# Streamed weight products of a hybrid decoder trunk: three rounded-float matmuls on a split tile replaced by four plain float32 matmuls on 32-column strips

## The chip, the cores and the metric

The kernel runs on one core of one Trainium2 chip. The metric is the device time of one execution in microseconds (us); lower is better. Matrix products run on TensorE (PE in the profile; its loads of the stationary operand are PEld), elementwise work on VectorE (DVE), ScalarE (ACT) and GpSimd (POOL), and SyncE (SP) issues nearly all transfers.

## The reference

The trunk has two layers over 272 tokens (16 meta tokens and 256 of the sequence) with a residual stream of width 1024. Everything is float32.

```python
for layer in range(DEPTH):                       # DEPTH = 2
    u = rmsnorm(h, attn_norm[layer])
    ... = jnp.split(u @ w_in[layer], offsets, axis=-1)      # 13 pieces, 7088 columns
    o_mla, o_gla, o_hgrn = three token mixers
    gates = jax.nn.sigmoid(gate_logits).reshape(B, L, 3, D_MODEL)
    mixed = (gates[:, :, 0] * (o_mla @ w_mla_o[layer]) + gates[:, :, 1] * (o_gla @ w_gla_o[layer])
             + gates[:, :, 2] * (o_hgrn @ w_hgrn_o[layer]))
    h = h + mixed @ w_out[layer]
    u = rmsnorm(h, ffn_norm[layer])
    if layer % 2 == 0:
        h = h + swiglu(u, w_ff_gate, w_ff_up, w_ff_down)    # width 2816
    else:
        h = h + moe_swiglu(u, ...)                          # top 2 of 8 experts, width 3584
```

## The kernel before

The residual stream stays in SBUF, transposed: `hT[:, m, :]` holds 128 of the 1024 features (partitions) by 272 tokens. The dense weights stream past it. A **job** is one weight tile of 128 output features, laid out in memory as `[128, 8 x 128]` (512 KB), that is eight blocks of 128 x 128, and there are 220 jobs: the input projections (`dq` ... `gate`), the output projections of the mixers (`wo`, two outputs of four blocks each), `wout`, then in layer 0 the dense feed-forward (`fg`, `fu`, `fd`), and layer 1's own. The table of jobs and the **side steps** hung between their halves (attention heads `mla`, chunked linear attention `la`) are written out by hand in `layer_jobs` and `build_schedule`; each engine runs its share of them in that order.

A job goes through four hands. SP lands the tile in `raw`, a ring of `RAW` = 6. ACT rounds it to TensorE's float32r format (`split_hi`, L728, into `hi`, a ring of 4). DVE subtracts (`split_lo`, L1039), which gives the rest, `lo`. The activations are held as such pairs too (`UH` and `UL`, `XH` and `XL` before the feed-forward, `HH` and `HL` in it, `OH` and `OL` after the mixers), each made by one ACT or DVE instruction for the high part and one DVE instruction for the low. PE then makes every **product**, one 128 x 128 block times 272 or 256 token columns, in three float32r matmuls that accumulate in one bank: high by high, high by low, low by high (L1592 to L1594):

```python
MM(ps, h, xh_, start=first, stop=False)
MM(ps, h, xl_, start=False, stop=False)
return MM(ps, l, xh_, start=False, stop=last)
```

`stream` (L1596) makes the products of half a job, and outputs alternate between banks 0 and 1. The side steps on PE are plain float32 matmuls and transposes with 128, 64 or 16 stationary columns. In layer 1 some jobs leave out the 16 meta tokens, and so have 256 columns.

Layer 1 ends in the experts: 8 items of 42 chunks of 1 MB (`chunk`, a ring of 14, L596), with 24 float32 matmuls for each chunk (L1907, L1924). Their stationary operand is 32 tokens wide; four of them follow each other on the four 32-column strips of the array, and each reads its own 256 columns of the chunk. SP issues the first chunks when the last job's tile is issued and the last `wo` is done.

Of the kernel before, what the change touches and what calls it, by code (L numbers as in the profile page):

```python
# [18 lines left out]
F32, F32R, I32 = mybir.dt.float32, mybir.dt.float32r, mybir.dt.int32  # L19
# [4 lines left out]
P = 128  # L24
# [28 lines left out]
RAW, HI, LOOK, LOOK_LO = 6, 4, 3, 2  # L53
# [157 lines left out]
def mla_steps(layer):  # L211
    out = [("ss", 0), ("vm", 0)]
    for h in range(0, HEADS, 2):
        for s in ("qk", "nrm", "sc", "rc", "pt"):
            out += [(s, h), (s, h + 1)]
        out += [("pv", h + 1)]
    return [(layer, s, i) for s, i in out + [("ot", t) for t in range(4)]]
# [27 lines left out]
def build_schedule():  # L245
# [4 lines left out]
    for layer in range(DEPTH):  # L250
# [9 lines left out]
        heads = [s for s in mla if s[1] != "ot"]  # L260
# [6 lines left out]
        for s in mla[len(heads):]:  # L267
            side.setdefault(end + s[2] // 2, []).append(s)
# [15 lines left out]
def bass_hybrid_trunk(nc, A, out):  # L284
# [7 lines left out]
    for layer, kind, i in jobs:  # L292
# [6 lines left out]
        nsilu += kind in ("q", "r", "hg", "fu")  # L299
# [12 lines left out]
    ACT_PART = {"ss", "vm", "qk", "nrm", "sc", "rc", "pt", "ot", "gz", "pre", "scan", "mul1", "mul2", "vt", "kt",  # L312
                "o"}
    DVE_PART = {"ss", "qk", "ks", "nrm", "sc", "rc", "pt", "pv", "ot", "gz", "scan", "mul1", "mul2", "mul3", "kt",
# [3 lines left out]
    MLA_NAMES = {"ss", "vm", "qk", "ks", "nrm", "sc", "rc", "pt", "pv", "ot"}  # L318
# [22 lines left out]
    with ExitStack() as ctx:  # L341
# [33 lines left out]
        landing = ExitStack()  # L375
        raw = [sb(f"raw{i}", [P, 1024], c=landing) for i in range(RAW)]
        landing.close()

        lo = [sb(f"lo{i}", [P, 1024], F32R, mix) for i in range(RAW)]
        hi = [sb(f"hi{i}", [P, 1024], F32R, mix) for i in range(HI)]  # L380
        UH = sb("UH", [P, KD, T], F32R, mix)
        UL = sb("UL", [P, KD, T], F32R, mix)
# [3 lines left out]
        OH = sb("OH", [P, 4, T], F32R, tok)  # L386
        OL = sb("OL", [P, 4, T], F32R, tok)
# [37 lines left out]
        HH = sb("HH", [P, NF, T], F32R, dense)  # L425
        HL = sb("HL", [P, NF, T], F32R, dense)
        XH = sb("XH", [P, KD, T], F32R, dense)
        XL = sb("XL", [P, KD, T], F32R, dense)
# [25 lines left out]
        late = sb("late", [P, 2924])  # L454
# [22 lines left out]
        hi_made, lo_made = sem("hi_made"), sem("lo_made")  # L477
# [4 lines left out]
        mix_done, mixed_hi = sem("mix_done"), sem("mixed_hi")  # L482
        x_hi, x_ready = sem("x_hi"), sem("x_ready")
# [11 lines left out]
        u_whole, u_hi, u_split = sem("u_whole"), sem("u_hi"), sem("u_split")  # L495
# [56 lines left out]
        def squares_of_act(phase, m):  # L552
# [3 lines left out]
        need_u = {g: n for n, g in enumerate(g for g, (_, k, i) in enumerate(jobs)  # L556
                                             if i == 0 and k in ("dq", "wout"))}
        whole_before = {0: 0, 2: 1, 3: 2}
# [157 lines left out]
        def _(act):  # L716
# [3 lines left out]
            def split_hi(g):  # L720

                layer, kind, i = jobs[g]
                n = tile_source(layer, kind, i)[1]
                n = n[0] * n[1]
                act.wait_ge(landed[g % RAW], 16 * (g // RAW + 1))
                if g >= HI:
                    act.wait_ge(stream_done, of_job[g - HI]["part"] + of_job[g - HI]["parts"])
                A_(hi[g % HI][:, 0:n], raw[g % RAW][:, 0:n], ACT.Copy).then_inc(hi_made, 1)  # L728

# [8 lines left out]
            def raw_hi(m):  # L738

                drained(act, norm_after[1] + m)  # L740
                A_(XH[:, m, :], hT[:, m, :], ACT.Copy,
                   scale=par[:, 0, PCOL["ffn"] + m:PCOL["ffn"] + m + 1]).then_inc(x_hi, 1)
# [28 lines left out]
            def evacuate(g):  # L771
# [23 lines left out]
                elif kind == "fg":  # L795
                    x = ez[:, j["silu"] % 2, c]
# [16 lines left out]

            def mixture_hi(g):

                layer, kind, i = jobs[g]
                if kind == "wo" and ORDER[i // 4] == 2:
                    for m in (2 * i, 2 * i + 1):
                        act.wait_ge(mix_done, mixed_by(layer, 0, m))
                        c = live(layer, kind)  # L820
                        A_(UH[:, m, c], mixed[:, m, c], ACT.Copy).then_inc(mixed_hi, 1)

            def mla(layer, name, i):
# [54 lines left out]
                elif name == "ot":  # L878

                    act.wait_ge(mla_dve, N(layer, "pv", 2 * i + 1, "dve"))  # L880
                    act.wait_ge(stream_done, J(layer, "wo", 11)["part"] + 2)
                    A_(OH[:, i, asks(layer):], OT[:, i, asks(layer):], ACT.Copy).then_inc(mla_act, 1)

# [59 lines left out]
            split_hi(0)  # L943
            norm(0)
            for g in range(1, LOOK):
                split_hi(g)
# [4 lines left out]
            for g in range(NG):  # L951
                if g + LOOK < NG:
                    split_hi(g + LOOK)
                if g in norm_before:
                    if g in ff_start:
                        square(phase, KD - 1)
                        raw_hi(KD - 1)
# [5 lines left out]
                for half in range(2):  # L963
                    if half == 0 and g:
                        mixture_hi(g - 1)
# [1066 lines left out]
```

## Time and profile before

| | |
|---|---|
| time, median of 3 runs | 1753.08 us (1751.44 to 1755.46) |
| span of the profiled execution | 1735.9 us |
| what lies around the span, against the median | 17.2 us |
| PE, PEld busy in the span | 1694.7 us (98%), 1414.8 us (81%) |
| DVE, ACT, POOL busy | 676.6, 579.9, 123.7 us |
| dense part, to the first expert matmul | 852.5 us |
| expert loop on PE | 852.5 to 1724.5 us |

The page has no time of its own for the profiled execution, so its span is set against the median of the runs. PE's records deserve a word: a float32 matmul leaves two records, a float32r matmul leaves one. The loop has 8 x 42 x 24 = 8064 matmuls, and the trace has 10752 + 5376 = 16128 records of them. The length of a record (about 290 ns, 379 ns) covers the pipeline and overlaps with its neighbours, so that the rate is read from one start to the next.

### The profile page before, as it was taken

How to read it: one execution, taken by the hardware profiler on the slowest of the kernel's cores; microseconds unless marked ns; L12 is line 12 of the kernel's file. 1: busy time of each engine (PE TensorE's matmuls, PEld its weight loads, DVE VectorE, ACT ScalarE, POOL GpSimd, SP SyncE). 2: the span in 40 equal slices, each digit the busy share in tenths (PEclk: the TensorE clock that was granted, in tenths of full speed). 3: DMA queues.
4: the chain of work that ended last, by engine and by line, in shares of the span. 5: the costliest groups of instructions: out<-in, count | busy, mean ns of one | idle time of the engine just before them, and what ended most of it. 6: DMA issues, size and time to landing. Idle time of an engine off the chain costs nothing.

```text
span 1735.9 us, 50787 instructions
## 1 busy us (share of the span) xinstructions
PE 1694.7 (98%) x22518; PEld 1414.8 (81%) x22518; DVE 676.6 (39%) x1309; ACT 579.9 (33%) x1190; POOL 123.7 (7%) x126
## 2 busy tenths in 40 slices
PE   8999999999998999999999999999999999999997
PEld 7999989999997999998877777777777777777754
DVE  7768687776646768777201010010100101001010
ACT  6778776543345777885300000000000000000000
POOL 0000001100010000002120201102011020110200
PEclk9999999999999999999999999999999999999999
DMA  6434334455454434335999999999999999999994
GB/s 227 134 98 134 122 110 146 158 178 175 161 176 162 137 120 135 126 130 167 419 413 419 401 419 408 411 419 402 418 409 411 419 401 415 403 403 416 386 418 192
DMA packets 89903, 485.98 MB, mean 280 GB/s; under 512 B 12684, under 2 KB 15660, under 8 KB 46416
## 3 DMA queue, kind: packets, MB, share of 16 engines
q1 hardware_dynamic: 83936, 476.12, 70.5%
q0 software_dynamic: 5616, 6.57, 1.6%
q8 instruction: 179, 2.93, 0.7%
q14 instruction: 28, 0.23, 0.0%
q10 hardware_dynamic: 144, 0.13, 0.0%
HBM read 476.65 MB, written 7.40 MB: 279 GB/s over the span
## 4 chain that ended last, share of the span: by engine, by line
PE 87%; ACT 5%; DVE 3%; DMA 2%; issue 1%; SPq 0%; POOLq 0%; POOL 0%; ACTq 0%; DVEq 0%
PE bank L1907 32%; PE bank L1924 17%; PE bank L1592 11%; PE bank L1594 10%; PE bank L1593 10%; DMA chunk<-in_w_exp 2%; ACT hi L728 1%; PE bank L1668 1%; PE bank L1708 1%; PE bank L1771 1%; PE bank L1787 1%; ACT ez L765 0%; DVE lo L1039 0%; DVE S L1346 0%; PE bank L1760 0%
## 5 line engine op out<-in xcount | busy, mean ns | idle before, releaser
L1907 PE MATMUL bank<-chunk,xt 128*32 128x256 f32 x10752 | 582.4, 379 | 1.8 <-DMA chunk<-in_w_exp 0.9
L1907 PEld LDWEIGHTS bank<-chunk,xt 128*32 128x32 f32 x10752 | 419.8, 110 | 162.5 <-DMA chunk<-in_w_exp 1.9
L1592 PE MATMUL bank<-UH,hi 128*128 128x272 f32 (+1 forms) x1024 | 309.4, 302 | 8.9 <-DVE UL L1052 5.6
L1594 PE MATMUL bank<-UH,lo 128*128 128x272 f32 (+1 forms) x1024 | 295.3, 288 | 0.0
L1593 PE MATMUL bank<-UL,hi 128*128 128x272 f32 (+1 forms) x1024 | 294.2, 287 | 0.0
L1924 PE MATMUL bank<-chunk,turned_hs 128*32 128x256 f32 x5376 | 291.7, 379 | 0.0
L1541 DVE TENSOR_TENSOR hs<-sg,bank 128x512 f32<-128x512 f32 x24 | 16.5, 688 | 693.5 <-PE bank L1907 693.5
L1039 DVE TENSOR_TENSOR lo<-raw,hi 128x1024 fp32r<-128x1024 f32 (+1 forms) x220 | 265.7, 1213 | 42.2 <-ACT hi L728 41.8
L1924 PEld LDWEIGHTS bank<-chunk,turned_hs 128*32 128x32 f32 x5376 | 208.3, 110 | 81.7
L728 ACT ACTIVATE hi<-raw 128x1024 fp32r<-128x1024 f32 (+1 forms) x220 | 229.5, 1044 | 107.1 <-PE bank L1594 105.5
L1592 PEld LDWEIGHTS bank<-UH,hi 128*128 128x128 f32 x1024 | 194.5, 190 | 19.5 <-issue 15.7
L1017 ACT ACTIVATE sg<-bank 128x512 f32<-128x512 f32 (+1 forms) x32 | 19.0, 595 | 553.0 <-PE bank L1907 553.0
L1593 PEld LDWEIGHTS bank<-UL,hi 128*128 128x128 f32 x1024 | 195.2, 191 | 0.3
L1594 PEld LDWEIGHTS bank<-UH,lo 128*128 128x128 f32 x1024 | 194.6, 190 | 0.0
L1024 ACT ACTIVATE ysb<-bank,pairs 128x256 f32<-128x256 f32 x24 | 9.6, 471 | 283.7 <-PE bank L1924 283.7
L1592 PE MATMUL bank<-XH,hi 128*128 128x272 f32 x352 | 102.3, 291 | 0.0
L1594 PE MATMUL bank<-XH,lo 128*128 128x272 f32 x352 | 102.0, 290 | 0.0
L1593 PE MATMUL bank<-XL,hi 128*128 128x272 f32 x352 | 101.5, 288 | 0.0
L695 POOL DMA_INDIRECT y_rows<-ysb,pairs x21 | 33.5, 1596 | 546.0 <-ACT ysb L1024 541.8
L1593 PEld LDWEIGHTS bank<-XL,hi 128*128 128x128 f32 x352 | 66.5, 189 | 0.0
L1592 PEld LDWEIGHTS bank<-XH,hi 128*128 128x128 f32 x352 | 66.4, 189 | 0.0
L1594 PEld LDWEIGHTS bank<-XH,lo 128*128 128x128 f32 x352 | 66.3, 188 | 0.0
(335 smaller groups left out, 1775.2 us busy)
## 6 DMA issues: line engine op xcount, KB each, us to landing
chunk<-in_w_exp SPq DMA_DIRECT2D x336, 1024.0 KB, 23.5
raw<-in_w_dense SPq DMA_DIRECT2D x212, 512.0 KB, 3.3
raw<-in_w_dense SPq DMA_DIRECT2D x8, 384.0 KB, 3.2
wuq<-in_w_uq SPq DMA_DIRECT2D x2, 1024.0 KB, 8.4
hT<-in_tokens SPq DMA_DIRECT2D x4, 272.0 KB, 3.5
wukv<-in_w_ukv SPq DMA_DIRECT2D x2, 512.0 KB, 9.0
y_rows<-acc SPq DMA_DIRECT2D x1, 1024.0 KB, 18.7
u_rows<-u_strips SPq DMA_DIRECT2D x1, 1024.0 KB, 19.2
```

Of the source, the lines that this page charges most:

```text
L695: pool.indirect_dma_start(y_rows[:], bass.IndirectOffsetOnAxis(rows[:, t, 0:1], 0), ysb[:, t, :], None, compute_op=ALU.add).then_inc(y_add ...
L728: A_(hi[g % HI][:, 0:n], raw[g % RAW][:, 0:n], ACT.Copy).then_inc(hi_made, 1)
L1017: A_(sg[p0:P, 0:2 * DQ], bank[0][0:n, 0:2 * DQ], ACT.Silu)
L1039: TT(lo[g % RAW][:, 0:n], raw[g % RAW][:, 0:n], hi[g % HI][:, 0:n].bitcast(F32), ALU.subtract).then_inc(lo_made, 1)
L1592: MM(ps, h, xh_, start=first, stop=False)
L1593: MM(ps, h, xl_, start=False, stop=False)
L1594: return MM(ps, l, xh_, start=False, stop=last)
L1668: ins = MM(Ma[:, 0:T], wuq[:, t, i * P:(i + 1) * P], dqT[:, t, :], start=t == 0, stop=t == 1)
L1708: ins = MM(bank[2][VDIM * q:VDIM * q + VDIM, lo_:T], vtok[:, b, c], keys[:, q, w_], start=b == 0, stop=b == 2)
L1771: ins = MM(L[:, n * P:(n + 1) * P], KE[a:b, t, c], QE[a:b, t, c], start=True, stop=True)
L1907: ins = MM(bank[b_ + t // 2][q * ROWS:(q + 1) * ROWS, t % 2 * DQ:(t % 2 + 1) * DQ], xt[:, t, kt0 + r, :], w_[:, (r * NQ + q) * DQ:(r * NQ ...
L1924: ins = MM(bank[4 + t // 2][q * ROWS:(q + 1) * ROWS, t % 2 * DQ:(t % 2 + 1) * DQ], turned_hs[:, at:at + ROWS], w_[:, (r * NQ + q) * DQ:(r ...
```

## The change

The high and low parts go. PE multiplies the landed tile itself, in plain float32, and each 128 x 128 block is taken as four blocks of 32 stationary columns, which go to the four column strips of the array and write the four quarters of the bank's partitions. What made the parts goes as well: `split_hi`, `split_lo`, the ACT and DVE instructions for `UH` ... `OL`, the side step `ot`, and the semaphores between them. One float32 tensor stands for each pair (`U`, `XF`, `H`, `OG`, and `OT` and `mixed` as they are). The ring `raw` grows from 6 to 10 tiles, in the room that the parts leave. The expert part is the same.

```diff
-RAW, HI, LOOK, LOOK_LO = 6, 4, 3, 2
+RAW = 10
...
-            def split_hi(g):
...
-                A_(hi[g % HI][:, 0:n], raw[g % RAW][:, 0:n], ACT.Copy).then_inc(hi_made, 1)
...
-                for k in range(KD):
-                    act.wait_ge(u_whole, KD * whole_before[phase] + k + 1)
-                    A_(UH[:, k, :], mixed[:, k, :], ACT.Copy).then_inc(u_hi, 1)
...
-            def split_lo(g):
...
-                TT(lo[g % RAW][:, 0:n], raw[g % RAW][:, 0:n], hi[g % HI][:, 0:n].bitcast(F32),
-                   ALU.subtract).then_inc(lo_made, 1)
...
+                for k in range(KD):
+                    STT(U[:, k, :], hT[:, k, :], gain[:, k:k + 1], rr[:], ALU.mult, ALU.mult).then_inc(u_ready, 1)
...
-                    x = ez[:, j["silu"] % 2, :]
-                    TT(x, x, ps, ALU.mult).then_inc(free, 1)
-                    drained(dve, o)
-                    st(CP(HH[:, i, :], x))
-                    st.wait()
-                    TT(HL[:, i, :], x, HH[:, i, :].bitcast(F32), ALU.subtract).then_inc(silu_done, 1)
+                    TT(H[:, i, :], ez[:, i % 2, :], ps, ALU.mult).then_inc(free, 1)
...
-            def product(ps, g, k, row, xh_, xl_, first, last, c0=0):
-
-                h, l = hi[g % HI][:, c0:c0 + P], lo[g % RAW][:, c0:c0 + P]
-                MM(ps, h, xh_, start=first, stop=False)
-                MM(ps, h, xl_, start=False, stop=False)
-                return MM(ps, l, xh_, start=False, stop=last)
+            def product(ps, g, x, first, last, c0):
+
+                for q in range(NQ):
+                    rows_ = slice(q * ROWS, (q + 1) * ROWS)
+                    ins = MM(ps[rows_], raw[g % RAW][:, c0 + q * ROWS:c0 + (q + 1) * ROWS], x, start=first, stop=last)
+                return ins
...
                 if half == 0:
-                    pe.wait_ge(hi_made, g + 1)
-                    pe.wait_ge(lo_made, g + 1)
+                    pe.wait_ge(landed[g % RAW], 16 * (g // RAW + 1))
...
-                            pe.wait_ge(mla_dve, N(layer, "ot", k, "dve"))
-                        ins = product(bank[oo % 2][:, c], g, k, k, OH[:, k, c], OL[:, k, c], k == 0, k == 3,
-                                      k * 256 + half * P)
+                            pe.wait_ge(mla_dve, N(layer, "pv", 2 * k + 1, "dve"))
+                        x = (OG if i >= 4 else OT)[:, k, c]
+                        ins = product(bank[oo % 2][:, c], g, x, k == 0, k == 3, k * 256 + half * P)
```

On PE, in layer 0's token mixers, this is a piece with one side step of an attention head (L1678 and L1681, whose lines are L1584 and L1587 in the change), before; `32x272` or `128x272` is the size of what an instruction writes:

```order
L1592 MATMUL bank<-UH,hi 128x272
L1593 MATMUL bank<-UL,hi 128x272
L1594 MATMUL bank<-UH,lo 128x272
L1678 MATMUL bank<-C,qsq 128x1 x3
L1681 MATMUL bank<-qsq,C 128x272
L1592 MATMUL bank<-UH,hi 128x272
```

And the same side step on PE in the change, with the jobs on both sides of it:

```order
L1496 MATMUL bank<-U,raw 32x272 x48
L1584 MATMUL bank<-C,qsq 128x1 x3
L1587 MATMUL bank<-qsq,C 128x272
L1496 MATMUL bank<-U,raw 32x272 x32
L1584 MATMUL bank<-C,qsq 128x1 x3
L1496 MATMUL bank<-U,raw 32x272 x48
```

The side steps stand between the same jobs; between the 128-column matmuls there were, the product's matmuls now write 32 partitions each. Counted over the whole of PE's program from the first product to the last, there are 142 such places, and neighbouring instructions differ in the class of their width (up to 32, 64, 128) 71 times before and 307 times in the change.

On ACT, in a run of gate jobs of layer 0, before (L763 to L769 are the four steps of a gate's sigmoid, L877 is the copy that the attention step `pv` waits for):

```order
L874 ACTIVATE pr<-pr,sm 16x16
L728 ACTIVATE hi<-raw 128x1024
L763 ACTIVATE mixed<-bank,guard 128x272
L765 ACTIVATE mixed<-mixed,guard 128x272
L767 ACTIVATE mixed<-mixed 128x272
L769 ACTIVATE mixed<-mixed 128x272
L728 ACTIVATE hi<-raw 128x1024
L877 ACTIVATE ptf<-bank 128x384
```

And the same piece of ACT in the change (the line numbers are those of the changed kernel):

```order
L838 ACTIVATE pr<-pr,sm 16x16
L736 ACTIVATE mixed<-bank,guard 128x272
L738 ACTIVATE mixed<-mixed,guard 128x272
L740 ACTIVATE mixed<-mixed 128x272
L742 ACTIVATE mixed<-mixed 128x272
L841 ACTIVATE ptf<-bank 128x384
```

Of each job ACT keeps the evacuation, and no instruction on the weight tile stands between it and the side steps.

## Rows read from the trace of the kernel before

**Rows 1.** The page's chain that ended last, by line

```profile
PE bank L1907 32%; PE bank L1924 17%; PE bank L1592 11%; PE bank L1594 10%; PE bank L1593 10%; DMA chunk<-in_w_exp 2%; ACT hi L728 1%; PE bank L1668 1%; PE bank L1708 1%; PE bank L1771 1%; PE bank L1787 1%; ACT ez L765 0%; DVE lo L1039 0%; DVE S L1346 0%; PE bank L1760 0%
```

**Rows 2.** Stretches: length, busy us (records) of PE, PEld, DVE, ACT, POOL; clock

```profile
310.00:460.00 150.00, 150.00 (x1189) 149.84 (x1188) 105.47 (x170) 66.89 (x90) 4.64 (x6) 1.00 0.52 172
...
538.40:545.00 6.60, 6.55 (x32) 6.43 (x33) 6.33 (x17) 2.92 (x9) 0.00 (x0) 0.61 0.02 7
...
1000.00:1700.00 700.00, 699.05 (x12952) 505.30 (x12948) 58.85 (x102) 29.80 (x70) 63.93 (x63) 1.00 1.02 410
```

**Rows 3.** Groups by line and form: the products, one L1592 record each

```profile
L1592 PE MATMUL bank<-UH,hi 128*128 128x272 f32 x704 | 214.7, 305 | 8.0 <-DVE UL L1052 5.6 <-DVE Q L1113 1.1 <-DVE O L1129 0.5
...
L1592 PE MATMUL bank<-XH,hi 128*128 128x272 f32 x352 | 102.3, 291 | 0.0
...
L1592 PE MATMUL bank<-UH,hi 128*128 128x256 f32 x320 | 94.7, 296 | 0.8 <-DVE O L1129 0.6 <-DVE UL L1180 0.3
...
L1592 PE MATMUL bank<-HH,hi 128*128 128x272 f32 x176 | 50.9, 289 | 1.4 <-DVE HL L1157 1.4
...
L1592 PE MATMUL bank<-OH,hi 128*128 128x272 f32 x96 | 28.7, 299 | 2.1 <-DVE OL L1206 1.4 <-DVE O L1129 0.7
L1592 PE MATMUL bank<-OH,hi 128*128 128x256 f32 x96 | 27.9, 291 | 2.4 <-DVE OL L1206 1.5 <-DVE O L1129 0.9
```

**Rows 4.** PE in order of time (start, us), 34 records, then 19 records

```profile
379.76 0.29 PE L1592 MATMUL bank<-XH,hi 128*128 128x272 f32 x1
...
383.92 0.29 PE L1592 MATMUL bank<-XH,hi 128*128 128x272 f32 x1
...
822.35 0.28 PE L1592 MATMUL bank<-UH,hi 128*128 128x256 f32 x1
...
824.48 0.28 PE L1592 MATMUL bank<-UH,hi 128*128 128x256 f32 x1
```

**Rows 5.** Groups by line and form: the expert loop's matmuls

```profile
L1907 PE MATMUL bank<-chunk,xt 128*32 128x256 f32 x10752 | 582.4, 379 | 1.8 <-DMA chunk<-in_w_exp 0.9 <-DVE xt L1527 0.8
...
L1924 PE MATMUL bank<-chunk,turned_hs 128*32 128x256 f32 x5376 | 291.7, 379 | 0.0
```

**Rows 6.** PE in order of time: plain float32 on the whole array

```profile
42.87 1.08 PE L1668 MATMUL bank<-dqT,wuq 128*128 128x272 f32 x4
43.78 0.62 PE L1670 MATMUL bank<-dqT,wukv 128*128 128x272 f32 x2
```

**Rows 7.** PE in order of time: where the stationary width changes

```profile
97.97 0.66 PE L1787 MATMUL bank<-S,Q 128*64 128x128 f32 x8
98.56 0.39 PE L1592 MATMUL bank<-UH,hi 128*128 128x272 f32 x1
...
271.84 0.27 PE L1696 MATMUL bank<-C,pr 128*128 128x128 f32 x1
271.95 0.27 PE L1697 MATMUL bank<-C,pr 128*128 128x128 f32 x1
272.15 0.18 PE L1699 MATMUL bank<-C,pr 16*16 16x16 f32 x1
```

**Rows 8.** PE in order of time: the first products behind a side step

```profile
181.05 0.37 PE L1592 MATMUL bank<-UH,hi 128*128 128x272 f32 x1
181.26 0.29 PE L1593 MATMUL bank<-UL,hi 128*128 128x272 f32 x1
```

**Rows 9.** Waits of PE in 20:840 (us, times, longest), first two and last of ten

```profile
PE bank L1708 <- ACT ptf L877: 4.0, 4, 1.0
PE bank L1771 <- DVE S L1346: 3.2, 4, 1.4
...
PE bank L1592 <- DVE UL L1180: 0.5, 2, 0.3
```

**Rows 10.** The page's costliest groups: the high part of the tiles

```profile
L728 ACT ACTIVATE hi<-raw 128x1024 fp32r<-128x1024 f32 (+1 forms) x220 | 229.5, 1044 | 107.1 <-PE bank L1594 105.5
```

**Rows 11.** SP in order of time: the first chunks' issue

```profile
820.23 5.83 SPq L596 DMA_DIRECT2D chunk<-in_w_exp  x10
```

More of the change, by code:

```diff
@@ L17 @@
 from concourse import mybir
-F32, F32R, I32 = mybir.dt.float32, mybir.dt.float32r, mybir.dt.int32
+F32, I32 = mybir.dt.float32, mybir.dt.int32
 ALU = mybir.AluOpType
@@ L216, in mla_steps @@
         out += [("pv", h + 1)]
-    return [(layer, s, i) for s, i in out + [("ot", t) for t in range(4)]]
+    return [(layer, s, i) for s, i in out]
 def la_steps(layer, unit):
@@ L298, in bass_hybrid_trunk @@
         ngate += kind == "gate"
-        nsilu += kind in ("q", "r", "hg", "fu")
+        nsilu += kind in ("q", "r", "hg")
         of_job.append(j)
@@ L424, in bass_hybrid_trunk @@
         dense = ExitStack()
[L425 to L428, printed above, removed]
+        H = sb("H", [P, NF, T], c=dense)
+        XF = sb("XF", [P, KD, T], c=dense)
         dense.close()
@@ L554, in squares_of_act @@
             return KD * phase - KD // 2 + m + 1 if phase else m // 2 + 1
-        need_u = {g: n for n, g in enumerate(g for g, (_, k, i) in enumerate(jobs)
-                                             if i == 0 and k in ("dq", "wout"))}
-        whole_before = {0: 0, 2: 1, 3: 2}
+        need_u = {g: n for n, g in enumerate(g for g, (_, k, i) in enumerate(jobs) if i == 0 and k == "dq")}
         ff_start = {g for g, (_, k, i) in enumerate(jobs) if i == 0 and k == "fg"}
@@ L718, in _ @@
             A_ = nc.scalar.activation
-            def split_hi(g):
[L722 to L727, printed above, removed]
-                A_(hi[g % HI][:, 0:n], raw[g % RAW][:, 0:n], ACT.Copy).then_inc(hi_made, 1)
             def square(phase, m):
@@ L812, in evacuate @@
                     sigmoid(gate_of(b, m)[:, c], ps, gate_made, (free, o // 2 + 1))
[L814 to L821, printed above, removed]
             def mla(layer, name, i):
@@ L956, in _ @@
                         square(phase, KD - 1)
-                        raw_hi(KD - 1)
+                        feed(KD - 1)
                         root(phase)
@@ L1171, in finish @@
                 if kind == "fg":
-                    x = ez[:, j["silu"] % 2, :]
+                    x = ez[:, i % 2, :]
                     dve.wait_ge(fg_silu, i + 1)
                     st(TT(x, x, rr[:], ALU.mult))
-                if kind == "wout" and layer == 0 and i < KD - 1:
-                    raw_lo(i)
-                if kind == "wo" and ORDER[i // 4] == 2:
-                    for m in (2 * i, 2 * i + 1):
-                        dve.wait_ge(mixed_hi, KD * layer + m + 1)
-                        TT(UL[:, m, c], mixed[:, m, c], UH[:, m, c].bitcast(F32), ALU.subtract).then_inc(u_ready, 1)
                 if kind == "f":
@@ L1394, in _ @@
             norm(0, gains[0])
-            for g in range(1, LOOK_LO):
-                split_lo(g)
             l0, l1 = (par[:, l, PCOL["lb"]:PCOL["lb"] + 4] for l in range(2))
@@ L1624, in stream @@
                 if kind == "fd" and i == 0 and half == 0:
-                    pe.wait_ge(silu_done, J(layer, "fu", NF - 1)["silu"] + 1)
+                    drained(pe, J(layer, "fu", NF - 1)["out"])
                 for k in range(*((0, 4) if half == 0 else (4, n))):
@@ L1632, in stream @@
                             pe.wait_ge(x_ready, k + 1)
-                        xx = XH[:, k, :], XL[:, k, :]
+                        x = XF[:, k, :]
+                    elif kind == "wout":
+                        if i == 0:
+                            pe.wait_ge(mix_done, mixed_by(layer, 0, k))
+                        x = mixed[:, k, c]
                     else:
                         if g in need_u:
-                            pe.wait_ge(u_ready, 8 * need_u[g] + k + 1)
-                        xx = UH[:, k, c], UL[:, k, c]
-                    ins = product(bank[o % 2][:, c], g, k, k, *xx, first and k == 0, last and k == n - 1, k * P)
+                            pe.wait_ge(u_ready, KD * need_u[g] + k + 1)
+                        x = U[:, k, c]
+                    ins = product(bank[o % 2][:, c], g, x, first and k == 0, last and k == n - 1, k * P)
                 if half == 1:
```

101 lines of the change are left out of this document (26 added, 75 removed).

## The prediction

> **What bounds the kernel now.** I read the chain that ended last first [rows 1]. PE's lines make up nearly all of it: the expert loop 49% (L1907, L1924), the three product lines 31%. ACT's hi L728 has 1%, the chunk transfers 2%. Then the stretches [rows 2]: in 310:460, pure feed-forward, PE is busy 150 of 150 us at a clock of 1.00 (the upper of its two levels, 2.4 GHz), while DVE has 105 and ACT 67 us; in 1000:1700 PE is busy 699 of 700. So PE's own rate of work sets the time nearly everywhere, and what the removed ACT and DVE instructions cost is worth only what PE waits for them. PE's waits in 20:840 are ten rows, from 4.0 us down to 0.5 [rows 9], and all ten sum to 21.6 us. That is all that relief of ACT and DVE can return there. The question is therefore what a product costs on PE in the one form and in the other.
>
> **A product now.** In the feed-forward, 33 intervals of the three float32r matmuls go from 379.76 to 383.92, 126.1 ns each, so a product of 272 columns takes 378 ns. In layer 1, 18 intervals of 256 columns go from 822.35 to 824.48, 118.3 ns each: 355 ns [rows 4].
>
> **A product in the change.** The trace has no strip matmul of the dense weights, but its expert loop runs the same instruction form: 128 rows, 32 stationary columns, float32, four strips in turn. Its 12952 records in 700 us [rows 2] are 54.05 ns apart. A reader may take 54 ns for a matmul; it is half a matmul, since 10752 + 5376 records [rows 5] stand for 8064 matmuls, as told above. So a matmul takes 108.1 ns and four of them, a whole block of 256 columns, 432 ns. With 272 columns that is 459 ns in proportion, 458 if the 5.8 ns over 1024 cycles of 2.4 GHz is fixed. A second row gives the same from another side: L1668's four records from 42.87 to 43.78 are two plain float32 products of 272 columns on the whole array, 455 ns each [rows 6]. So the four strips run at once, and do together what one whole matmul does, in the same time. I take 458 and 432 ns.
>
> The page "FP8 and Floating Point Precision" of the Trainium skill (TensorE Precision Notes) says that true float32 goes through the array in four passes; the trace agrees, for 272 columns in four passes at 2.4 GHz are 453 ns, beside the 455 measured.
>
> **The sum.** The products are counted by their L1592 records [rows 3]: 704 + 352 + 176 + 96 = 1328 with 272 columns, 320 + 96 = 416 with 256.
> - 1328 x (458 - 378) ns = +106.2 us
> - 416 x (432 - 355) ns = +32.0 us
>
> **Changes of width.** Where the stationary width changes, PE pauses: L1696 to L1697 is 0.11 us apart, L1697 to the 16-column L1699 is 0.20 [rows 7], that is +0.09 us. The eight records of the 64-column L1787 take 0.59 us from 97.97 to the next product at 98.56; four pairs at their inner rate (0.10 each) would be 0.41, so some 0.18 us go inside the excursion, half at its first pair, half at its end. With the entry's 0.09 that makes 0.27 for the whole excursion at most; I take 0.24, 0.12 for each change. The change makes every product 32 columns wide among side steps of mostly 128, so the 71 changes of width become 307: 236 x 0.12 = +28.3 us. Bounds: 0 (if loads of 32 columns overlap what L1787's didn't) and twice that, +57 us, since no row shows a change between a whole-array matmul and four strips in full stream.
>
> A float32r product also pays for standing behind a plain float32 step: 181.05 to 181.26 is 0.21 us where 0.126 is usual [rows 8], +0.083. All is plain float32 afterwards, so this goes, at 142 places: -11.8 us. Bounds 0 and -11.8.
>
> "TensorEngine Tiling (Array Packing)" of the Trainium skill (Key Properties) says that changing the tiling mode, not just the tile, drains TensorE. That speaks against this change, and rows 7 agree in kind. By the page alone, with a drain at each change but no size, nothing could be summed; the 28.3 us stand on the rows.
>
> **Waits that go.** ACT has 1.04 us less for each tile [rows 10], and PE's job of eight products grows from 3.02 to 3.66 us. So PE is late and ACT is early: the waits for ptf and S [rows 9], 7.2 us, should fall to about 1. The other eight rows, 14.4 us, stand at the starts of layer 1, of `wo`, `wout` and `fd`, behind chains of ACT and DVE that end in a split; the split goes and the chain before it stays, and I let 5.6 us of them stand. That leaves 6.6 of 21.6: -15 us. Bounds 0 and -21.6. What hides the remaining ACT and DVE work is the longer PE job; nothing is moved behind a new wait: PE's wait for `landed` has ten tiles of lead, 512 KB per 3.66 us, which is 143 GB/s where the loop gets 410 [rows 2].
>
> **Start and clock.** At the kernel's start the tile's hi and the UH/UL chain leave the path, but the constants' transfer stays on it: -3 us, bounds 0 and -5. In 538.4:545, at layer 1's start, the granted clock is 0.61 on average [rows 2]: a part of it at the lower level, 1.2 GHz, after PE had idled. That costs 6.6 x 0.39 = 2.6 us. With less idling and no pauses between the first products it may go: I take -2 us, bounds 0 and -2.6.
>
> **The expert part.** The loop is the same, at PE's rate. PE waits in it for a chunk 2.9 us in all (0.9 of it in [rows 5], 1.9 on its loads). The first chunk is issued at 820.23 [rows 11], 32.3 us before the loop; SP can issue it only when the last `wout` tile has its place in the ring, and with ten places that is four jobs sooner, while the eight `wout` jobs take 8 x 8 x 77 ns = 4.9 us more. The lead grows by 8 us or more, the ring of 14 fills first: -2.9 us, bounds 0 and -2.9.
>
> Sum: 106.2 + 32.0 + 28.3 - 11.8 - 15 - 3 - 2 - 2.9 = **+131.8 us**. The span of 1735.9 us becomes 1867.7; with the 17.2 us around it, which nothing here changes, and against the median of 1753.08, I predict **1885 us**.
>
> **Rivals.**
> - *Drains weigh more* (0.11). A strip stream has four matmuls in flight and a whole-array step must see all four out; at twice my price 28.3 us more, 1913 us. For it: the 0.18 us inside L1787's excursion are more than an entry. Against it: L1699's and L1787's entries cost the same 0.09 at widths 16 and 64.
> - *Loads come into the open* (0.10). Now PEld is busy 149.84 of 150 us in the feed-forward: the load of 128 columns, not the 113 ns of 272 columns, sets the 126 ns. If the strips' loads (eight a product by records) showed in the same proportion, 13/113, a product would take some 40 ns more, 70 us in all: 1955 us. Against it: in the loop PEld is busy 505 of 700 us and the rate is that of the columns.
> - *Width changes are free and the waits all go* (0.07). 106.2 + 32.0 - 11.8 - 21.6 - 5 - 2.6 - 2.9 = 94.3: 1847 us.
> - *A strip product takes two passes* (0.03, the one on the other side). Mechanism: four strips reading one and the same x, not four pieces of a chunk as in the loop, need half the streaming. A product would take 229 and 216 ns, 1328 x 149 + 416 x 139 ns = 256 us less, and 1753 - 256 + 28 - 12 - 10 = 1503, with some new waits for ACT, whose gate steps PE would then overtake, so about 1520 us. It decides as soon as a product is below about 380 ns. Against it: rows 6, where one x is streamed once through the whole array, still take 455 ns.
> - *It nets out* (0.01): terms of both signs cancel within 0.2%. Nothing in the rows brings a product to 380 ns.
>
> "Perfetto Trace Analysis" of the Trainium skill (Engine Utilization) has float32 in low and high parts at half the array's output rate, not a quarter; by that the two-pass case would hold. The measured 455 ns decide against it.
>
> **How the numbers follow.** My forecast has 0.68. Slower by more than 0.2% holds for it and for three rivals: 0.68 + 0.11 + 0.10 + 0.07 = 0.96; faster 0.03, same 0.01. (0.2% is about what a measurement of this kernel tells from no change.) Within the forecast the bounds of width changes and waits give 1862 to 1905. The range of 8 in 10 reaches into the two neighbours: 1858, eleven above the free case, since some price for width changes is measured, to 1918, beyond the case of heavy drains. Left out are the loads in the open (0.10), the two-pass case, no change, and part of the free case (0.04).
>
> **What would show it.** In the profile after, feed-forward records of L1496 should be 57 ns apart, 458 ns for eight records; ACT's busy time falls by at least 230 us [rows 10], DVE's by more; the first expert matmul starts near 852.5 + 132 + 3 = 987 us and the loop takes 872 us as before, a few less. At a side step the gap between records of different width should be near 0.2 us and the first strips some 0.05 us late. PE's waits before the loop should sum to some 7 us. I am wrong if the records in the feed-forward are far from 57 ns (28 is the two-pass case, 62 the open loads), or if 236 changes of width cost far from 28 us, or if ACT shows a new wait.

## The result, and the profile of the changed kernel

| | before | change |
|---|---|---|
| time, median | 1752.26 us (4 runs, 1751.41 to 1755.46) | 1895.16 us (4 runs, 1893.46 to 1895.53) |
| span of the profiled execution | 1735.9 us | 1893.4 us |
| ACT, DVE busy | 579.9, 676.6 us | 357.4, 387.0 us |

The change makes the kernel slower: ratio 1.0806, 95% interval 1.0789 to 1.0822. The two medians are 142.9 us apart; forecast were 131.8 us and 1885 us, with a range of 1858 to 1918.

The page of the change, a line of its first part (busy time by engine) and one of its fourth (the chain that ended last, by line), answers to [rows 1]:

```profile
PE 1869.0 (99%) x31238; PEld 1326.6 (70%) x31238; DVE 387.0 (20%) x965; ACT 357.4 (19%) x930; POOL 113.6 (6%) x126
...
PE bank L1496 43%; PE bank L1813 31%; PE bank L1830 15%; PE bank L1574 1%; PE bank L1666 1%; PE bank L1592 1%; PE bank L1584 1%; PE bank L1677 1%; PE bank L1614 1%; PE bank L1693 0%; PE bank L1688 0%; PE bank L1787 0%; DMA C<-in_consts 0%; PE bank L1644 0%; PE bank L1653 0%
```

ACT and DVE lost 222.5 and 289.6 us of work, and PE, already the bound, got more: the product line L1496 alone is 43% of the chain, where the three float32r lines were 31%. What a product costs stands in two stretches of the change, one mostly of the feed-forward and one of the loop, which answer to [rows 2] (length, busy us and records of each engine, clock, DMA share, GB/s):

```profile
360.00:520.00 160.00, 160.00 (x2780) 90.66 (x2776) 27.34 (x62) 15.43 (x34) 3.84 (x5) 1.00 0.42 143
...
1050.00:1850.00 800.00, 796.98 (x14591) 670.40 (x14587) 65.56 (x114) 34.48 (x81) 74.21 (x73) 1.00 1.02 407
```

160 us over 2780 records are 57.55 ns each. A strip matmul leaves two records and a product has four strips, so a product of 272 columns takes 460 ns here. The median over all products, from the start of one to the start of the next, is 458 ns (432 ns with 256 columns): the forecast's prices to the nanosecond. The difference is a norm: its four matmuls stand in this stretch, and from the start of the product before them (379.01) to that of the next (380.69) it takes 1.2 us more than a product. The stretch 310:460 of [rows 2], which the prediction calls pure feed-forward, also begins with products of `wout` and holds this norm.

The weight loads are busy 90.66 of 160 us, where they had filled the engine's time in [rows 2]. They did not come into the open: the product costs what the columns of the expert loop had cost.

PE's waits from 20 us to the loop's start (us in total, times, longest), which answer to [rows 9], ten rows there:

```profile
PE bank L1496 <- DVE U L989: 1.7, 1, 1.7
PE bank L1787 <- DVE sel L1393: 1.3, 1, 1.3
PE bank L1813 <- DVE xt L1430: 0.8, 1, 0.8
PE bank L1496 <- DVE H L1087: 0.7, 1, 0.7
PE bank L1490 <- ACT gt L712: 0.4, 1, 0.4
```

The second and third rows lie behind the last product, where before had them too. The waits for ptf and S are gone, as is each wait for a low part. ACT's busy time fell by 222.5 us, where the prediction wanted at least 230, the time of L728 alone: busy time counts overlapping instructions once, and by the sum of their lengths ACT lost 245.7 us. DVE's fell by more, as forecast.

### The profile page after: what moved, and what is told of

It reads as the page before. It is cut to its first block, busy times and chain, and to the rows that moved or that the text cites. A ratio compares the mean times of both kernels' runs of the same rounds, so it can differ in the third digit from the quotient of the medians.

```text
span 1893.4 us, 67348 instructions
## 1 busy us (share of the span) xinstructions
PE 1869.0 (99%) x31238; PEld 1326.6 (70%) x31238; DVE 387.0 (20%) x965; ACT 357.4 (19%) x930; POOL 113.6 (6%) x126
## 4 chain that ended last, share of the span: by engine, by line
PE 98%; issue 0%; DMA 0%; DVE 0%; SPq 0%; ACT 0%; POOLq 0%; POOL 0%; ACTq 0%
PE bank L1496 43%; PE bank L1813 31%; PE bank L1830 15%; PE bank L1574 1%; PE bank L1666 1%; PE bank L1592 1%; PE bank L1584 1%; PE bank L1677 1%; PE bank L1614 1%; PE bank L1693 0%; PE bank L1688 0%; PE bank L1787 0%; DMA C<-in_consts 0%; PE bank L1644 0%; PE bank L1653 0%
## 5 line engine op out<-in xcount | busy, mean ns | idle before, releaser
L1813 PEld LDWEIGHTS bank<-chunk,xt 128*32 128x32 f32 x10752 | 492.4, 110 | 105.5 <-issue 18.4
L1496 PE MATMUL bank<-U,raw 128*32 128x272 f32 (+1 forms) x7168 | 430.8, 391 | 3.0 <-DVE U L989 1.7
L1496 PEld LDWEIGHTS bank<-U,raw 128*32 128x32 f32 x7168 | 223.6, 110 | 167.7 <-issue 16.9
L1830 PEld LDWEIGHTS bank<-chunk,turned_hs 128*32 128x32 f32 x5376 | 249.3, 110 | 41.6
L1496 PE MATMUL bank<-XF,raw 128*32 128x272 f32 x2816 | 161.7, 392 | 0.0
L1496 PEld LDWEIGHTS bank<-XF,raw 128*32 128x32 f32 x2816 | 91.4, 110 | 70.0 <-issue 0.4
L1496 PE MATMUL bank<-H,raw 128*32 128x272 f32 x1408 | 80.9, 392 | 0.7 <-DVE H L1087 0.7
L1496 PEld LDWEIGHTS bank<-H,raw 128*32 128x32 f32 x1408 | 55.3, 110 | 26.2 <-issue 1.1
L1496 PE MATMUL bank<-OG,raw 128*32 128x272 f32 (+1 forms) x1024 | 61.1, 387 | 0.0
L1496 PE MATMUL bank<-mixed,raw 128*32 128x272 f32 (+1 forms) x1024 | 58.2, 386 | 0.0
L1496 PEld LDWEIGHTS bank<-mixed,raw 128*32 128x32 f32 x1024 | 32.9, 110 | 23.1
L1496 PEld LDWEIGHTS bank<-OG,raw 128*32 128x32 f32 x1024 | 31.4, 110 | 23.0 <-issue 2.4
```

The lines of the kernel that those rows point to most:

```text
L1496: ins = MM(ps[rows_], raw[g % RAW][:, c0 + q * ROWS:c0 + (q + 1) * ROWS], x, start=first, stop=last)
L1813: ins = MM(bank[b_ + t // 2][q * ROWS:(q + 1) * ROWS, t % 2 * DQ:(t % 2 + 1) * DQ], xt[:, t, kt0 + r, :], w_[:, (r * NQ + q) * DQ:(r * NQ ...
L1830: ins = MM(bank[4 + t // 2][q * ROWS:(q + 1) * ROWS, t % 2 * DQ:(t % 2 + 1) * DQ], turned_hs[:, at:at + ROWS], w_[:, (r * NQ + q) * DQ:(r ...
```

## Where the 143 us are

The execution of before that was profiled first, on which the prediction rests, lacked some 14 us of pauses in the expert loop that every other profiled execution shows, so I profiled the kernel before a second time (`base`) and compare with that one.

> The kernel before, unchanged, profiled once more. Its first profile had a span of 1735.9 us where its timed runs take 1752; the changed kernel's span is only 1.8 us under its time. And the changed kernel's expert loop, which the change does not touch, took 886.6 us in its profile against 871.9 us. Theory A (the loop's extra 14.6 us are not of the change: they are there in most executions of the kernel before too, and its first profile was one without them): span near 1750 us, the loop 885 to 888 us, the first expert matmul again at 852.5 us. Rival (the change costs the loop 14.6 us, by its longer program or by the state it leaves): span 1736 us again, the loop 872 us.

Measured: 1752.52 us (10 runs), ratio 1.0005, interval 0.9995 to 1.0016; the profiled execution took 1751.88 us with a span of 1750.0. The same 820 us of the loop, first in the trace of [rows 1] to [rows 11]:

```profile
900.00:1720.00 820.00, 819.05 (x15177) 590.91 (x15172) 65.55 (x114) 34.48 (x81) 74.11 (x73) 1.00 1.01 406
```

and then in base:

```profile
900.00:1720.00 820.00, 816.98 (x14991) 689.69 (x14985) 65.70 (x115) 34.48 (x81) 74.22 (x73) 1.00 1.01 406
```

186 records fewer at 54.05 ns are 10.1 us less work done in the same time. Only 2.1 us of it show as idle time of PE, since the matmul records overlap; the queue of weight loads shows it better. Its wait in 840:1900 of base (us, times, longest) is the row below; the same wait is 1.4 us in the first trace and 18.4 in the change:

```profile
PEld bank L1907 <- issue: 18.7, 31, 1.3
```

The 17.2 us that the prediction put "around the span" were mostly these pauses; what really lies around it is 1.9 us in base and 1.8 in the change.

The two spans now differ by 143.4 us, as the times do (142.9). By the starts of records:

| us | base | change | difference |
|---|---|---|---|
| first product starts | 12.94 | 11.20 | -1.7 |
| last record of a product starts | 837.83 | 976.75 | +140.7 between the two |
| first expert matmul | 852.93 | 995.40 | +3.6 behind the last product |
| loop | 885.6 | 886.6 | +1.0 |

Of the 140.7 us, 1328 x 80 + 416 x 78 ns = 138.7 are the products, 458 and 432 ns against 378 and 354. At the 142 places with a side step I measured the time from the start of the last product before it to the start of the second one behind it, less two products and less waits: summed over all places it is 27.5 us more than in base. PE's idle time between first and last product goes from 22.7 to 2.7 us, -20.0. And the stretches at half clock between them shrink from 10.2 to 3.4 us; PE was busy in 7.5 and 3.4 us of them, and half of that is what the lower clock costs, so -2.0. That makes 144.2, 3.5 us too much. These lie between products away from the side steps: outside idle time and half clock, such intervals run 4.1 us over the usual 378 and 354 ns in base and 0.5 us over 458 and 432 in the change. A record is longer than the distance to the next one, so a short hold-up of the next leaves no idle time. Which hold-ups these were was not followed up.

## Experiments on the price of the form

**One whole-array matmul for each product.** `whole` keeps everything of the change but the strips:

```diff
-                for q in range(NQ):
-                    rows_ = slice(q * ROWS, (q + 1) * ROWS)
-                    ins = MM(ps[rows_], raw[g % RAW][:, c0 + q * ROWS:c0 + (q + 1) * ROWS], x, start=first, stop=last)
-                return ins
+                return MM(ps, raw[g % RAW][:, c0:c0 + P], x, start=first, stop=last)
```

> The change with one matmul of 128 stationary columns on the whole array for each block in place of four on strips; all else as in the change. Theory (a product costs 458 ns in either form, and the changes of width cost what the strips cost over it): the feed-forward as before at 458 ns a product, the 142 places with side steps lose 0.28 us each as far as these are 128 wide, in all 27.6 + 11.8 = 39 us less before the loop, first expert matmul at 956 us, time 1856 us. By my forecast's price of 0.12 us for each of 236 changes it would be 28 us less, 1867 us. Rival (a load of 128 float32 columns does not hide behind its own product as four loads of 32 on strips do): product over 458 ns, time 1895 us or more.

Measured: 1864.01 us (4 runs), ratio 1.0632, interval 1.0614 to 1.065; the change itself lies 31.2 us above it. Its feed-forward:

```profile
360.00:520.00 160.00, 160.00 (x700) 132.66 (x699) 28.16 (x64) 13.02 (x29) 1.28 (x2) 1.00 0.43 143
```

A matmul leaves two records here too: 160 us over 700 are 228.6 ns, 457 ns a product (the records that reach over the two ends count for more where they are fewer), and the medians over all products are 458 and 432 ns as in the change. So strips and whole array cost the same for a product, and the difference of 31 us lies elsewhere: 27.7 us between the first and the last product, 2.5 behind the last, where the clock differs (below). The theory's 39 us less did not come; the forecast's own price, 28 us less and 1867 us, is nearer. One stretch shows what stands between products; first the change, from a run of 12 products over a side step of whole-array matmuls to the next products, and then over a side step that ends 16 columns wide:

```profile
37.88 5.71 PE L1496 MATMUL bank<-U,raw 128*32 128x272 f32 x96
43.52 1.19 PE L1574 MATMUL bank<-dqT,wuq 128*128 128x272 f32 x4
44.54 0.62 PE L1576 MATMUL bank<-dqT,wukv 128*128 128x272 f32 x2
45.09 3.87 PE L1496 MATMUL bank<-U,raw 128*32 128x272 f32 x64
...
110.45 2.04 PE L1496 MATMUL bank<-U,raw 128*32 128x272 f32 x32
112.43 0.44 PE L1699 MATMUL bank<-C,ob 128*128 128x128 f32 x2
112.79 0.23 PE L1701 MATMUL bank<-C,ob 16*128 16x16 f32 x1
112.95 2.04 PE L1496 MATMUL bank<-U,raw 128*32 128x272 f32 x32
```

The same two places in whole:

```profile
37.47 5.77 PE L1494 MATMUL bank<-U,raw 128*128 128x272 f32 x24
43.07 1.08 PE L1571 MATMUL bank<-dqT,wuq 128*128 128x272 f32 x4
43.99 0.62 PE L1573 MATMUL bank<-dqT,wukv 128*128 128x272 f32 x2
44.45 3.83 PE L1494 MATMUL bank<-U,raw 128*128 128x272 f32 x16
...
106.78 2.10 PE L1494 MATMUL bank<-U,raw 128*128 128x272 f32 x8
108.71 0.38 PE L1696 MATMUL bank<-C,ob 128*128 128x128 f32 x2
109.03 0.23 PE L1698 MATMUL bank<-C,ob 16*128 16x16 f32 x1
109.18 2.10 PE L1494 MATMUL bank<-U,raw 128*128 128x272 f32 x8
```

The first goes from 37.88 to 45.09 with strips, 7.21 us, and from 37.47 to 44.45 without, 6.98: 0.23 us for the way into the side step and the way out. The second takes 2.50 and 2.40 us: here the 16-column step changes the width in whole as well, so only 0.10 is added. Over all 142 places whole needs 1.1 us less than base, the change 27.5 more: 28.6 us for 236 more changes of width, 0.121 us each on average, where I had taken 0.12. A place whose side steps are all 128 columns wide costs 0.23 us on average (109 places, from the change against base).

"TensorEngine Tiling (Array Packing)" of the Trainium skill (Key Properties) says that a change of tiling mode drains TensorE. These places agree in kind: with strips the way in and out costs 0.23 us that it does not cost without. 0.121 us is the size that a change has here; that a drain takes this time, and not something else in the change of mode, no run here shows.

The same rows decide a second term. In base the second place is

```profile
101.18 0.39 PE L1592 MATMUL bank<-UH,hi 128*128 128x272 f32 x1
101.41 0.29 PE L1593 MATMUL bank<-UL,hi 128*128 128x272 f32 x1
...
102.80 0.38 PE L1793 MATMUL bank<-C,ob 128*128 128x128 f32 x2
103.11 0.23 PE L1795 MATMUL bank<-C,ob 16*128 16x16 f32 x1
103.27 0.39 PE L1592 MATMUL bank<-UH,hi 128*128 128x272 f32 x1
```

From 101.18 to 103.27 are 2.09 us, less four products of 378 ns 0.58; in whole 2.40 less four of 458 ns is 0.57. So a float32r product behind a plain float32 step pays nothing that a plain one does not. The gap of 0.23 us from the first record to the second (0.21 in [rows 8]) has its like in whole, where everything is plain float32:

```profile
109.18 0.50 PE L1494 MATMUL bank<-U,raw 128*128 128x272 f32 x1
109.52 0.39 PE L1494 MATMUL bank<-U,raw 128*128 128x272 f32 x1
```

That is 0.34 us where 0.229 is usual. Over all 142 places the distance from the first product to the second has a median of 0.515 us in whole and 0.462 in base, 0.057 and 0.084 over the usual. The gap belongs to the place and not to float32r.

**Two halves of 64 columns.** The loop of `product` runs twice over 64 columns instead of four times over 32:

```diff
-                for q in range(NQ):
-                    rows_ = slice(q * ROWS, (q + 1) * ROWS)
+                for q in range(2):
+                    rows_ = slice(q * HALF_P, (q + 1) * HALF_P)
```

> The change with two matmuls of 64 stationary columns for each block in place of four of 32. Theory (each change of width drains the array, whatever the widths): products 458 ns, the same number of excursions, time 1895 us. Rival (four strips in stream drain longer than wider ones, which is why the price was above my 0.12 us): between the whole array and the strips, 1875 to 1885 us.

Measured: 1888.1 us (4 runs), ratio 1.077, interval 1.0752 to 1.0788. Its feed-forward has 1392 records in 160 us, with four for each product 460 ns:

```profile
360.00:520.00 160.00, 160.00 (x1392) 100.11 (x1390) 27.39 (x63) 14.60 (x32) 3.06 (x4) 1.00 0.43 141
```

The 142 places cost 23.9 us more than in base, 3.6 less than in the change. At the 109 places whose side steps are 128 wide the two cost the same over base, 0.25 us with halves and 0.23 with strips. So it is leaving the whole-array mode that costs, not how finely the array is cut. Halves gain where a side step is 64 columns wide itself: at the 8 places where all are, they take 0.38 us less than base, and strips 0.09 less. The time lies between the theory's 1895 and the rival's 1875 to 1885. Of the 7.1 us under the change, the places are 3.6; in the profiled executions 1.7 more are half clock among the products (halves has none there), 1.4 stand behind the last product and 0.5 at the start.

**Strips in the feed-forward alone**, where no side step stands; all other jobs go over the whole array:

```diff
+                if jobs[g][1] not in ("fg", "fu", "fd"):
+                    return MM(ps, raw[g % RAW][:, c0:c0 + P], x, start=first, stop=last)
                 for q in range(NQ):
```

> Strips only in the feed-forward's 528 products, where no side step stands between them; the other 1216 products are one matmul on the whole array. The kernel with all products on the whole array took 1864.0 us, the change 1895.2 us. Theory (strips cost only where PE goes over to another width): as with the whole array everywhere, 1864 us, give or take one clock window of 3.4 us at half speed (1.7 us); product in the feed-forward 458 ns. Rival (strips cost something in every product): 528 / 1744 of the 31 us, 1873 us.

Measured: 1866.13 us (4 runs), ratio 1.0645, interval 1.0626 to 1.0663, 2 us from whole, with 528 of the 1744 products on strips. If the 31 us were spread over all products, it would be 1873. So strips among themselves are free within these 2 us, and the 28.6 us arise where they meet whole-array steps.

## Experiments on the relief and the ring

**The relief alone.** `relief` has the change's dataflow, ring and waits, but each product is three float32r matmuls at the old pace, of two tiles of zeros that are made once. It leaves out the real products, so its result is not the trunk's, and only the part before the expert loop is compared:

```diff
-                for q in range(NQ):
...
-                return ins
+                n = x.shape[-1]
+                MM(ps, ZW[:], ZX[:, 0:n], start=first, stop=False)
+                MM(ps, ZW[:], ZX[:, 0:n], start=False, stop=False)
+                return MM(ps, ZW[:], ZX[:, 0:n], start=False, stop=last)
```

> The change's data flow, waits and ring of ten, but each product is made as before in three float32r matmuls of 128 columns, from two constant tiles of zeros (so all products are zero and the routing is that of the plain input; the number of expert items may differ, and only the part before the loop is compared). It shows what taking the splits off ACT and DVE alone gives. Theory (PE's waits were 25 us before the loop and nearly all came from the splits; the rest was PE's own work): first expert matmul at 852.5 - 20 = 832 us, waits of PE before the loop under 8 us. Rival (with PE's job back at 3.0 us the waits for ACT's and DVE's side chains stay, since the longer job was what hid them in the change): 840 to 848 us.

Measured, in one execution: 1733.37 us. The first expert matmul starts at 832.09 against 852.93 in base, as expected, and PE idles 6.5 us between first and last product instead of 22.7. ACT and DVE have 15 and 31 us of work left in the 150 us stretch of [rows 2], and PE gains nothing there, because its pace is its own:

```profile
310.00:460.00 150.00, 149.38 (x1189) 149.03 (x1189) 30.84 (x70) 15.07 (x33) 2.31 (x3) 1.00 0.52 171
```

So all that the 512 us of removed ACT and DVE work are worth is 21 us, the half clock that went with the waits included (10.2 us among the products in base, 3.4 here). The change idles 2.7 us there, 4 less than relief: its longer product hides these, 3.2 of them the waits for S.

**The ring at its old depth**, the change with one number different:

```diff
-RAW = 10
+RAW = 6
```

> The change with the ring of landed tiles at 6 as before, all else as in the change. Theory (a tile is needed each 3.7 us and lands in 3.3 us; six tiles are enough, and ten hide nothing more): 1895 us, PE's waits before the loop as in the change, 1 us or less more. Rival (the longer lead is part of why PE's waits fell from 22 to 3 us): waits of PE on landed tiles, 1900 us or more.

Measured: 1890.13 us (4 runs, 1888.26 to 1894.57), ratio 1.0777, interval 1.0757 to 1.0796. In the profiled executions, spans 1892.9 and 1893.4, waits (2.7) and half-clock stretches before the loop are the same, so the deeper ring gives nothing. The median is 5 us lower, but the profiled execution is the slowest of the four, and the other three had more clock: a mean granted clock of 0.996 to 0.998 over the span, against its 0.994. At 1887 us of span, 0.004 of clock are 7.5 us, and the fastest of them is 6.3 us faster.

## Experiments on a version between

Where PE waits for the first low parts of a layer [rows 3], the plain form could be cheap: it needs neither high nor low part. `mix1` takes the first job of each layer as plain float32 on the whole array and all others as before; `mix2` the first two. The low parts are then made behind the whole norm, ACT's next split goes behind the norm too, and the wait for the constants moves behind the first job:

```diff
+        plain = {g + n for g in dq0 for n in range(2)}
...
+                if xl_ is None:
+                    return MM(ps, raw[g % RAW][:, c0:c0 + P], xh_, start=first, stop=last)
...
-            pe.wait_ge(const_landed, 16)
...
+                if g == 1:
+                    pe.wait_ge(const_landed, 16)
```

> The kernel before, with the first job of each layer (dq 0) made as plain float32 whole-array products from the landed tile and the unsplit u, so that the layer's start does not wait for a split; VectorE makes all eight u first and then the low parts, ScalarE's split of a later tile goes behind the norm, PE's wait for the constants goes behind that job. PE's work grows by 16 x 80 ns = 1.3 us. Theory (a layer's start waits for the chain square, root, u, high part, low part, and each product there is paced by the split, 0.76 us against 0.378): 2 to 3 us less at the kernel's start, 4 to 5 us at layer 1's, perhaps one clock window less, 1745 us. Rival (the low parts are only late one job further on: VectorE makes 8 x 0.94 us of u and low parts in either order): job 1 waits for them and the gain is under 3 us, 1750 us.

> As mix1, with the first two jobs of each layer plain, which gives VectorE and ScalarE 7.3 us for the eight low parts. PE's work grows by 2.6 us. Theory: job 2 finds its parts made, PE does not pause after its first product of a layer, 8 to 10 us less, 1743 us. Rival (mix1 already takes all, the second plain job only costs its 1.3 us): 1746 to 1747 us.

Measured: mix1 1753.21 us (12 runs), ratio 0.9993, interval 0.9981 to 1.0004, no difference: a miss, for the theory (1745) and for the rival's 1750 alike. Its waits in 5:700 (us, times, longest):

```profile
PE bank L1605 <- DVE mixed L1059: 2.5, 2, 1.7
...
PE bank L1607 <- DVE lo L1052: 2.2, 1, 2.2
PE bank L1607 <- DVE UL L1067: 2.0, 1, 2.0
```

In base the wait for UL in that stretch is 5.6 us. It has become 6.7 us in three pieces. The plain job covers 3.7 us, but the low parts, now behind the whole norm and the tiles' own low parts, are later by about as much. With two plain jobs they have time; `mixed` stays at 2.5, UL is gone and this is left:

```profile
PE bank L1607 <- DVE lo L1052: 1.1, 1, 1.1
```

mix2 takes 1748.37 us (11 runs), ratio 0.9974, interval 0.9963 to 0.9984: 0.26% less than before, clear of its interval but small. I had expected 1743. In the profiled executions its loop starts at 848.60 against 852.93: the first product is 2.45 us earlier (10.49; the moved wait for the constants and the missing split were not taken apart), waits among the products are 2.9 us less and half clock costs 2.0 less, 32 products at 80 ns more take 2.6 us back and the way from the last product to the loop another 1.0. These add up to 3.9 of the 4.3 us. The loop then takes 2.7 us more than in base, because the 6.8 us of half clock from 847.2 on fall on its first chunks.

How much of the 5 us in the medians is the new order of work is not settled. The 11 executions of mix2 had a mean granted clock of 0.995 to 0.998, the 22 of before that ran beside them 0.991 to 0.994. One less the clock, times the span, is 7.3 us on average in mix2 and 12.9 in before: 5.6 us, as much as the whole gain. Whether mix2 keeps the clock up or met a better one by chance was not tested.

## The clock

The stretches at half clock (1.2 GHz instead of 2.4) were 3.4 or 6.8 us long, in other places in each kernel. Base (the last column but two is the clock):

```profile
13.00:19.00 6.00, 5.28 (x24) 4.51 (x24) 5.61 (x14) 4.05 (x7) 0.00 (x0) 0.72 1.00 411
536.00:544.00 8.00, 5.15 (x24) 4.85 (x24) 6.69 (x20) 4.33 (x10) 0.00 (x0) 0.57 0.38 154
838.00:846.00 8.00, 8.00 (x60) 8.00 (x60) 3.11 (x18) 4.68 (x11) 0.95 (x1) 0.79 1.02 423
846.00:853.00 7.00, 4.85 (x45) 4.47 (x48) 4.12 (x24) 4.83 (x7) 0.00 (x0) 1.00 1.01 419
```

The change:

```profile
13.00:19.00 6.00, 6.00 (x110) 3.38 (x104) 2.73 (x17) 1.09 (x4) 0.00 (x0) 1.00 1.02 414
625.00:630.00 5.00, 4.67 (x53) 2.92 (x57) 4.73 (x13) 0.00 (x0) 0.00 (x0) 0.66 1.00 410
980.00:985.00 5.00, 5.00 (x33) 5.00 (x32) 2.34 (x16) 3.91 (x7) 0.70 (x1) 0.66 1.04 406
987.00:995.00 8.00, 7.06 (x32) 6.90 (x32) 2.55 (x16) 3.54 (x4) 0.00 (x0) 0.57 0.88 354
```

Both have 13.6 us at 1.2 GHz before the loop. Layer 1's start got better, as forecast (6.8 to 3.4 us), and the kernel's start too (3.4 to 0), but the 32 matmuls of the gather behind the router (L1787, L1881 before) fell into 6.8 us of half clock and took 7.06 us:

```profile
987.49 7.06 PE L1787 MATMUL bank<-sel,utok 128*128 128x96 f32 x32 [1.31 <-DVE sel L1393]
```

where in base they take 3.81:

```profile
848.27 3.81 PE L1881 MATMUL bank<-sel,utok 128*128 128x96 f32 x32 [1.30 <-DVE sel L1490]
```

That is 3.3 of the +3.6 us behind the last product. The program ahead of the gather is the same in both kernels, and PE idles 1.3 us ahead of it in both; in whole the gather ran at full clock and took 3.81. Why the stretch falls there in one and not in the other stays open.

Nor is it a property of the change. Before the loop, the profiled executions of whole and halves have 6.8 us of half clock and that of ffstrips none. Executions of one kernel differ as well: of the 22 of before that ran beside mix2, the 12 at a mean granted clock of 0.993 or 0.994 have spans of 1748.9 to 1751.8 us, the 10 at 0.991 or 0.992 have 1753.1 to 1755.9. A difference of up to 5 us between two kernels here can be the clock's.

## Why the prediction held, and where it was off

- **What bounds the kernel**: right. 512 us of ACT and DVE work taken away gave 21 us (relief), and PE's own pace decided the rest.
- **Products, +106.2 and +32.0**: 138.7 measured. The step from half-matmul records of the loop to a product's price carried over to the nanosecond, and rows 6, one whole-array product, gave the same as four strips.
- **Width changes, +28.3**: 28.6, from whole and the change. The rows for it were the 0.09 us of side steps 16 and 64 wide, so that an average of 0.121 comes so near to 0.12 is partly luck: a way in and out costs 0.23 us at a 128-wide step, 0.14 where a 64-wide step stands beside, and nothing where all are 64 wide. The free case and the case of heavy drains fall with it.
- **Restart, -11.8: the step that failed.** The prediction read the 0.21 us between two record starts behind a side step as a penalty of float32r. Whole, without float32r, gained 1.1 us at the 142 places. These 10.7 us are about the distance between forecast and result, but only because the other misses, +9.6 and -8.5 us, nearly cancel.
- **Waits, -15**: -20.0. Where a split went the chain before it got shorter as well: 5.6 us should have stood at the starts of layers and phases, 2.4 do (U and H in the list of waits), and of the 1 us left for ptf and S none. Direction and place were right.
- **Start, -3; clock, -2**: -1.7, and -2.0 among the products, given back in the gather with +3.3. The clock of one execution says little here, as the section above shows, so this agreement is luck.
- **Expert part, -2.9: wrong.** The loop took 1.0 us more. SP issued the first chunks 46.7 us ahead of it,

```profile
948.72 15.14 SPq L582 DMA_DIRECT2D chunk<-in_w_exp  x14
```

  more than the 32.3 us of [rows 11]. But neither base nor the change has a wait for a chunk's transfer, on PE or on its loads; the 2.9 us stand in the first trace alone. The first expert matmul came at 995.4 us, not near 987, for the same reasons as the whole.
- **17.2 us around the span**: wrong by 15 us, without harm, since the loop's pauses are in both kernels.
- **Range**: the bounds that the prediction names, 0 to +57 for changes of width and 0 to -21.6 for waits, give 1850 to 1928 us around 1885, not 1862 to 1905. The result lies in either.

Added up from the forecast: +10.7 for the restart, +3.9 for the expert part, +3.6 behind the last product, +1.3 for the start, +0.8 for products and width, -5.0 for waits, -3.5 for the short hold-ups in base, together 11.8 us over 131.8, where the spans have 11.6. The forecast held because its two large terms, products and changes of width, were right; that the rest came out within 11 us owes something to misses of both signs.

## What to carry to other kernels

On a kernel that TensorE bounds, ask what one product costs in records' starts in each form before asking what the other engines save: here for a block of 128 x 128 and 272 columns three float32r matmuls take 378 ns and plain float32 takes 458, whatever the cut, so the low and high parts were worth their 512 us of hidden work. Column strips are free among themselves and cost about 0.12 us each time they meet a matmul on the whole array, in or out; choose the cut by what stands next to it. A gap between two record starts is a cost only if the whole piece, from steady work to steady work, is longer for it; and a trace's span should be checked against its own execution's time before its loops are taken for the usual ones. Where two kernels differ by a few us, compare their granted clocks first.

## What was not expected of the hardware

- PE pauses in the long loop in nine of the ten profiled executions: about 1 us at the 12th or 13th chunk of an item, in pieces that the profile gives to "issue", 3.5 to 6 us there in the last item, and 3 us or more at other chunks of the first. In all that is 15 us in base and 16 in the change. The first execution of the kernel before had 1.4 us. The cause was not tried.
- Half clock does not follow the sum of idling: the change and base both have 13.6 us of it before the loop, with 2.7 and 22.7 us of idle time among the products, and ffstrips, with 3.2 us of idle time there, has none.
- Of a product's 458 ns, neither one, two nor four stationary blocks change anything, though the loads' busy share goes from 83% to 63% to 57% in the three stretches above.
